# The second layer's mixer in steps between quarter blocks of its projections

**Profile.** One profiled execution on the slowest core, in us unless ns is written; L12 is line 12 of the kernel. 1 busy time (PEld: TensorE's weight loads), 2 busy tenths in 40 slices (PEclk: granted clock), 3 DMA queues, 4 the chain that ended last, 5 costly groups with the idle time before them and its releaser, 6 DMA issues.

```text
span 1749.6 us, 24541 instructions
## 1 busy us (share of the span) xinstructions
PE 1619.0 (93%) x9018; PEld 1372.9 (78%) x9018; DVE 1442.7 (82%) x1702; ACT 1119.2 (64%) x1344; POOL 98.4 (6%) x117
## 2 busy tenths in 40 slices
PE   6877999997988887699999999999999999999996
PEld 6656999996768666588888888888888888888885
DVE  5968888877574774599899899899899998998996
ACT  2464444444633522488888888888888888887885
POOL 0000000000340620000000000000000000000000
PEclk9988999999978987799999999999999999999998
DMA  9945988895411402199899899899899899998992
GB/s 348 358 164 193 317 309 305 312 320 169 143 51 51 143 2 72 55 360 379 324 361 379 318 371 378 320 364 382 313 369 373 319 372 344 356 366 316 368 375 95
DMA packets 215846, 490.53 MB, mean 280 GB/s; under 512 B 10300, under 2 KB 11816, under 8 KB 215720
## 3 DMA queue, kind: packets, MB, share of 16 engines
q1 hardware_dynamic: 213096, 482.80, 76.4%
q0 software_dynamic: 1152, 4.19, 0.6%
q10 hardware_dynamic: 1472, 1.89, 0.3%
HBM read 487.81 MB, written 1.05 MB: 279 GB/s over the span
## 4 chain that ended last, share of the span: by engine, by line
PE 79%; DVE 10%; ACT 3%; issue 3%; DMA 3%; POOL 1%; SPq 0%; DVEq 0%; ACTq 0%; POOLq 0%
PE bank L706 21%; PE bank L708 21%; PE bank L707 21%; PE bank L750 3%; PE bank L752 3%; PE bank L751 3%; PE bank L787 2%; PE bank L1120 2%; DMA ring<-in_ada_w 2%; DVE acc L1667 1%; DVE wl L1709 1%; PE bank L992 1%; DVE scratch L2156 1%; PE bank L984 1%; DMA ring<-in_even_w_in 1%
## 5 line engine op out<-in xcount | busy, mean ns | idle before, releaser
L1215 ACT ACTIVATE wh<-ring 128x1024 fp32r<-128x1024 f32 x820 | 861.9, 1060 | 351.1 <-PE bank L708 252.3
L1709 DVE TENSOR_TENSOR wl<-ring,wh 128x1024 fp32r<-128x1024 f32 x820 | 974.6, 1222 | 130.7 <-ACT wh L1215 101.6
L706 PE MATMUL bank<-wh,LH 128*128 128x512 f32 x1152 | 460.8, 400 | 21.0 <-DVE wl L1709 14.4
L708 PE MATMUL bank<-wh,LL 128*128 128x512 f32 x1152 | 452.8, 393 | 0.0
L707 PE MATMUL bank<-wl,LH 128*128 128x512 f32 x1152 | 452.5, 393 | 0.0
L706 PEld LDWEIGHTS bank<-wh,LH 128*128 128x128 f32 x1152 | 219.0, 190 | 71.8 <-DVE wl L1709 21.0
L708 PEld LDWEIGHTS bank<-wh,LL 128*128 128x128 f32 x1152 | 218.8, 190 | 47.1
L707 PEld LDWEIGHTS bank<-wl,LH 128*128 128x128 f32 x1152 | 219.3, 190 | 43.6
L706 PE MATMUL bank<-wh,actTh 128*128 128x512 f32 x560 | 218.9, 391 | 0.9 <-DVE actTl L1855 0.9
L708 PE MATMUL bank<-wh,actTl 128*128 128x512 f32 x560 | 218.0, 389 | 0.0
L707 PE MATMUL bank<-wl,actTh 128*128 128x512 f32 x560 | 218.0, 389 | 0.0
(11 more groups left out here) (255 smaller groups left out, 1261.3 us busy)
## 6 DMA issues: line engine op xcount, KB each, us to landing
ring<-in_odd_moe_w_gate SPq DMA_DIRECT2D x112, 1024.0 KB, 7.3
ring<-in_odd_moe_w_up SPq DMA_DIRECT2D x112, 1024.0 KB, 7.1
ring<-in_odd_moe_w_down SPq DMA_DIRECT2D x112, 1024.0 KB, 7.1
ring<-in_ada_w SPq DMA_DIRECT2D x48, 1024.0 KB, 6.2
ring<-in_odd_w_in SPq DMA_DIRECT2D x16, 1024.0 KB, 5.2
ring<-in_even_ffn_w_gate SPq DMA_DIRECT2D x14, 1024.0 KB, 5.3
ring<-in_even_ffn_w_up SPq DMA_DIRECT2D x14, 1024.0 KB, 5.4
ring<-in_even_ffn_w_down SPq DMA_DIRECT2D x14, 1024.0 KB, 5.7
```

Of the source, the lines that this page charges most:

```text
L706: pe.matmul(out, hi, wh[:, w, cols], start=start, stop=False)
L708: return pe.matmul(out, lo, wh[:, w, cols], start=False, stop=stop)
L1215: act.activation(wh[:, g % PARTS, :], w, ACT.Copy).then_inc(hi_ready, 1)
L1709: tt(wl[:, s, :], w, wh[:, s, :].bitcast(F32), ALU.subtract).then_inc(lo_ready, 1)
```

**Timings so far.**

| what | before |
|---|---|
| time, median of 3 runs | 1755.87 us (1751.28 to 1756.65) |
| profiled execution: its time, its span | 1751.68 us, 1749.6 us |
| TensorE busy (matmul) | 1619.0 us, 93% |
| VectorE busy | 1442.7 us, 82% |
| ScalarE busy | 1119.2 us, 64% |
| mean granted TensorE clock | 0.958 |

**Computes.**

```python
def _odd_mixer(h, w_in, conv_w, a_log, dt_bias, norm_g, w_out):
    proj = h @ w_in                       # 1024 x (4 * 1024 + 16)
    qkv, gate, beta_logit, a_logit = jnp.split(...)
    qkv = jax.nn.silu(_causal_depthwise_conv(qkv, conv_w))      # 4 taps over the tokens
    q, k, v = heads(...)                  # 8 heads of 128
    q = q * lax.rsqrt(jnp.sum(q * q, axis=-1, keepdims=True) + EPS)
    k = k * lax.rsqrt(jnp.sum(k * k, axis=-1, keepdims=True) + EPS)
    ...
    o = _chunk_gated_delta(q, k, v, g, beta).transpose(0, 2, 1, 3)
    o = o * lax.rsqrt(jnp.mean(o * o, axis=-1, keepdims=True) + EPS) * norm_g
    o = o * jax.nn.silu(gate)
    return o.reshape(bsz, seq, DN_WIDTH).astype(h.dtype) @ w_out
```

**Change tried.** The eight projections are put in the order keys of both groups, queries of group 0, values of both, queries of group 1, both gates. All but the gates are computed transposed (weights stationary, 256 tokens moving), so that channels lie on partitions as they leave. `dense` and `dense_turned` call a function after each of their four parts, and each such call issues some of the products of the chains of both groups; each group has its own buffers. Chunk pairs are handled by one instruction where there were two. The last convolution tap is applied by ScalarE on the way out of the bank, the others by VectorE, which reads the bank; beta and the squared inverse key norm enter the decay matrix by `wk`, a scale on its partitions, instead of by a row product, and values are scaled by the key norm. The output is squared, scaled and transposed for both groups at once, at the end.

```diff
+QS, KS, VS, GATES = ((0, 1), (2, 3), (4, 5), (6, 7))
+OIN = (KS[0], KS[1], QS[0], VS[0], VS[1], QS[1], GATES[0], GATES[1])
+TURN = {n: i for i, n in enumerate(OIN)}
+SQUARED = (KS[0], KS[1], QS[0], QS[1])
...
-STREAM += halves("oin", [0, 2, 4, 6, 1, 3, 5, 7]) + halves("oout", [0, 1])
+STREAM += halves("oin", OIN) + halves("oout", [0, 1])
...
-            def dense(names, tile, lhs, it=None, use=None, midway=None):
+            def dense(names, tile, lhs, it=None, use=None, between=None):
...
-                    if part == 1 and midway is not None:
-                        midway()
-
-            def dense_turned(names, tile, use=None):
+                    if between is not None:
+                        between(part)
+            def dense_turned(names, tile, use=None, between=None):
...
+            def project(n, between):
+                names = [("proj", n, i) for i in range(2)]
+                if n in GATES:
+                    dense(names, ("oin", n, 0), lhs_tile, between=between)
+                else:
+                    dense_turned(names, ("oin", n, 0), use=("h", 2) if n == OIN[0] else None, between=between)
...
-            def turn(g, r):
-                for t in range(NT):
-                    wait_emptied(pe, ("oin", g, r, t))
-                for j in range(2):
-                    transposes(("rt", g, r, j), [nat[:, t, c * P:(c + 1) * P] for c in (2 * j, 2 * j + 1) for t in range(NT)])
...
             def per_block(name, lhsT, rhs):
 
                 wait_free(pe, name)
-                for h in range(4):
-                    for rows in (top, low):
-                        mm = pe.matmul(bank(name)[rows, h * BLK:(h + 1) * BLK], lhsT(h)[rows, :], rhs(h)[rows, :], start=True, stop=True)
+                for c in range(2):
+                    for h in range(4):
+                        for rows in (top, low):
+                            at = (4 * c + h) * BLK
+                            mm = pe.matmul(bank(name)[rows, at:at + BLK], lhsT[rows, c, h, :], rhs[rows, c, h, :], start=True, stop=True)
                 signal_filled(mm, name)
...
-            for g in range(ODD_GROUPS):
-                project(g, 0, gate_logits if g == 0 else None)
-                for r in range(1, 4):
-                    project(g, r, lambda: turn(g, r - 1))
-                    if g == 0 and r == 2:
-                        decay_sums()
...
+            def level_y(g, s):
+                if s == LEVELS:
+                    wait_emptied(pe, ("dX", g, s - 1))
+                    join_blocks(("Y", g, s), low, LTx[g][top], Xb[g][top])
+                    return
+                pe.wait_ge(ct_ready, 2 * (s - 1) + g + 1)
+                wait_emptied(pe, ("x0", g) if s == 1 else ("dX", g, s - 1))
+                per_block(("Y", g, s), CTb[g], Xb[g])
+            def level_xu(g, s):
+                wait_emptied(pe, ("Y", g, s))
+                if s > 1:
+                    wait_emptied(pe, ("dU", g, s - 1))
+                per_block(("dX", g, s), Ub[g], Yb[g])
+                per_block(("dU", g, s), Yb[g], Ub[g])
...
+            def within_k0(part):
+                if part == 1:
+                    gate_logits()
+                if part == 3:
+                    decay_sums()
+            def within_k1(part):
+                if part in (1, 2):
+                    decays(part - 1)
+                if part == 3:
+                    key_products(0, 0)
+                    key_products(0, 1)
+                    square_sum(KS[0])
+            def within_q0(part):
+                if part == 1:
+                    natural_keys(0)
+                if part == 3:
+                    square_sum(KS[1])
+            def within_v0(part):
+                if part == 0:
+                    key_products(1, 0)
+                    key_products(1, 1)
+                    natural_keys(1)
+                if part == 1:
+                    turn_first(0)
+                if part == 2:
+                    level_y(0, 1)
+                    turn_first(1)
+                if part == 3:
+                    level_xu(0, 1)
+                    level_y(1, 1)
+            def within_v1(part):
+                if part % 2 == 0:
+                    s = 2 + part // 2
+                    level_y(0, s)
+                    level_xu(1, s - 1)
+                else:
+                    s = 2 + part // 2
+                    level_xu(0, s)
+                    level_y(1, s)
+                if part in (1, 2):
+                    query_products(0, part - 1)
+                if part == 3:
+                    square_sum(QS[0])
+            def within_q1(part):
+                s = 4 + part // 2
+                if part % 2 == 0:
+                    level_y(0, s)
+                    level_xu(1, s - 1)
+                else:
+                    level_xu(0, s)
+                    level_y(1, s)
+                if part in (0, 1):
+                    natural_values(0, part)
+                if part == 3:
+                    natural_values(1, 0)
+            def within_gate0(part):
+                if part == 0:
+                    level_y(0, 6)
+                    level_xu(1, 5)
+                    natural_values(1, 1)
+                if part == 1:
+                    join(0)
+                    level_y(1, 6)
+                if part == 2:
+                    join(1)
+                    first_values(0)
+                if part == 3:
+                    state(0)
+                    first_values(1)
+                    query_products(1, 0)
+            def within_gate1(part):
+                if part == 0:
+                    keys_on_state(0)
+                    state(1)
+                    query_products(1, 1)
+                if part == 1:
+                    second_values(0)
+                    keys_on_state(1)
+                    square_sum(QS[1])
...
+            project(KS[0], within_k0)
+            project(KS[1], within_k1)
+            project(QS[0], within_q0)
+            project(VS[0], within_v0)
+            project(VS[1], within_v1)
+            project(QS[1], within_q1)
+            project(GATES[0], within_gate0)
+            project(GATES[1], within_gate1)
+            second_output(1)
+            turn_output()
...
+            def last_tap(n):
+                r, g = n // 2, n % 2
+                for i in range(2):
+                    name = ("proj", n, i)
+                    wait_filled(act, name)
+                    for h in (2 * i, 2 * i + 1):
+                        col = 8 + 24 * (CONVW - 1) + 8 * r + 4 * g + h
+                        ins = act.activation(taps_of[n][:, h, :], bank(name)[:, h % 2 * TOK:(h % 2 + 1) * TOK], ACT.Copy, scale=colB[:, col:col + 1])
+                    ins.then_inc(tap_ready, 1)
+            def activate(n):
+                for i in range(2):
+                    wait_emptied(act, ("proj", n, i))
+                flat = taps_of[n].rearrange("p h t -> p (h t)")
+                tell(act.activation(flat, flat, ACT.Silu), silu_ready)
...
-                def first_tap(r):
...
+            def squares(n):
+                pool.wait_ge(silu_ready, TURN[n] + 1)
+                i = SQUARED.index(n)
+                if i:
+                    wait_filled(pool, ("ss", SQUARED[i - 1]))
+                v = taps_of[n].rearrange("p (i h) t -> p i (h t)", i=2)
+                tell(pool.tensor_tensor(sq, v, v, ALU.mult), sq_ready)
+            def inverse_norms(n):
+                wait_emptied(pool, ("ss", n))
+                link(pool.tensor_scalar(ssn[:, n, :], ssn[:, n, :], EPS, None, ALU.add))
+                tell(pool.tensor_tensor(rn[:, n, :], ssn[:, n, :], half_neg[:, 0:8], ALU.pow), rqk_ready)
+            def level_rows(g, s):
+                if s == 1:
+                    pool.wait_ge(lt_blocks_ready, g + 1)
+                else:
+                    wait_filled(pool, ("Y", g, s - 1))
+                tell(pool.tensor_tensor(CTf[g].rearrange("p (c n) -> p c n", n=BLK), LTf[g].rearrange("p (c n) -> p c n", n=BLK), row3(const("level", s * BLK, BLK), 8), ALU.mult), ct_ready)
...
+            def other_taps(n, i):
+                r, g = n // 2, n % 2
+                name = ("proj", n, i)
+                wait_filled(dve, name)
+                dve.wait_ge(tap_ready, 2 * TURN[n] + i + 1)
+                for w in range(CONVW - 2, -1, -1):
+                    back = CONVW - 1 - w
+                    for h in (2 * i, 2 * i + 1):
+                        col = 8 + 24 * w + 8 * r + 4 * g + h
+                        src = bank(name)[:, h % 2 * TOK:h % 2 * TOK + TOK - back]
+                        out = taps_of[n][:, h, back:TOK]
+                        ins = stt(out=out, in0=src, scalar=colB[:, col:col + 1], in1=out, op0=ALU.mult, op1=ALU.add)
+                    if w:
+                        link(ins)
+                    else:
+                        hand_over(ins, name)
...
+            def weigh_decays(g):
                 for c in range(2):
```

(173 more changed lines are left out.)

593 lines of the change are left out of this document (290 added, 303 removed).

**Effect.** Faster: a run takes 2.9% less time than it did.

| what | before | after |
|---|---|---|
| time, median | 1753.74 us (4 runs, 1751.28 to 1756.65) | 1703.22 us (4 runs, 1701.76 to 1706.09) |
| ratio, 95% interval | | 0.9713, 0.969 to 0.9736 |
| span of the profiled execution | 1749.6 us | 1702.0 us |
| mixer: first projection matmul to first matmul of `w_out` | 436.41 to 679.03: 242.6 us | 437.58 to 629.94: 192.4 us |
| TensorE idle in the mixer | 39.6 us | 17.0 us |

The kernel is 2.9% faster, and the mixer's 50.2 us are the whole of it: the spans differ by 47.6 us, since the mixer starts 1.2 us later and what follows takes 1.5 us more: from the first product of `w_out` to the first of the experts 57.0 instead of 56.0 us (the product with the router's weights takes 6.98 instead of 5.75 us, at a lower clock), and from there to the end 1015.1 instead of 1014.6 us.

A forecast was written before the change was run, and what follows sets the result against it. TensorE's own work was taken to bound the mixer: 180 us of products, plus a 14 us tail, less some 10 for the clock, about 184 us instead of 243. So 1755.9 becomes 1697 us, range 1676 to 1722.

The forecast's parts named there:

- The chains lie wholly on the path, and their products move between weight blocks: Second layer's mixer: 148 us of chains lie on the path; moved between weight blocks, they leave only TensorE's own work.
- Granted clock near 1 gives back some 10 us: Interleaved part of the mixer: a granted clock near 1 takes some 10 us off the sum.
- two prices beside it: Mixer chains: 960 64x64 blocks at 0.042 us, 41 us; 176 128x128 products at 0.19 us, 33 us.
- Eight projections take 89 us: Mixer projections after the change: six transposed, 96 matmuls of 0.12 us each; 89 us for all eight.
- The extra 1.5 us that the sum put on each transposed projection: Mixer projections: each of the six transposed ones takes 11.5 us instead of 10.
- the sum's 80 us for the eight projections of the kernel before: Mixer before the change: 384 matmuls of 512 columns at 0.208 us each, about 80 us.
- Other products about 17 us: Mixer, TensorE: sums of squares, decays, logits and the transposes that stay take about 17 us.
- Nothing net for VectorE: Mixer: VectorE, some 145 us of work, adds short waits in value and query blocks; nothing net allowed beyond the range.
- the rival in which VectorE misses every quarter's turn: Mixer: TensorE waits about 3 us in 32 quarters; with a low clock, 1770 us; chance of slower 0.03.
- A tail of 14 us overlaps nothing: End of the mixer: head norms and last transposes, some 14 us, overlap nothing.

**Why the prediction was right, and where its sum was off.**

**The outcome.** 1697 us was predicted with a range of 1676 to 1722, and 1703.2 measured against 1753.7 before (ratio 0.9713); faster was right, and the second layer's DeltaNet mixer as its place. The mixer was to fall from 243 to 184 us and fell from 242.6 to 192.4.

**The main cause.** TensorE no longer stands alone with one chain, that is with the dependent steps of one group of four heads, each of which waits for another engine. Its idle time in the mixer fell from 39.6 to 17.0 us, and its own work, most of it at the full clock now, from 203.0 to 175.4 us. Two changes make it so, and the runs price them. With the chains of the two groups one after another and behind the projections, all else of the rewrite kept, the kernel took 1762.5 us (ratio to before 1.0053) and the mixer 246.8 us, no better than before. With the groups side by side, still behind the projections, it took 1720.8 us and 211.1 us. With the chains between the quarters of the projections, as in the change, 1703.2 and 192.4 us. So, taken away in this order, the projections give 18.7 us of the mixer's gain and the neighbour group 35.7 us (17.5 and 41.7 us by the median times), while the merged and dropped work, alone, gives none: 4.2 us are lost against the old mixer. What it takes from TensorE (203.0 to 192.8 us of work) comes back as idle time (39.6 to 54.0 us). One group at a time between the quarters of the projections was not run, so how the two shares would come out in another order is open.

**"The chains lie wholly on the path, and their products move between weight blocks."** That step, the mechanism of the forecast, held: TensorE's idle time fell from 39.6 to 17.0 us. The forecast put the whole gain on the projections, though; with the groups side by side and nothing between the projections, 31.5 of the mixer's 50.2 us were already there.

**"Granted clock near 1 gives back some 10 us."** This term was too small, and two prices beside it too high. The forecast put 41 us for the 960 block products of 64x64 and 33 us for the 176 of 128x128, and took 10 off for the clock. They took 29.6 and 19.6 us: 25 us less instead of 10. Of these, 7 us are no gain of the change, as the same products took 66.9 us and not 74 in the kernel before; the prices had been read from pieces of the chain of waits in slow stretches. The other 17.7 us are a difference between the kernels. Their number did not change; before, they ran in stretches with a granted clock of 0.77 to 0.79, now in one of 1.00 (the clock has two levels, 1.2 and 2.4 GHz, and the share is a mean of both). In the kernel before, a product of 128x128 took 0.120 us where the clock was full and 0.234 where it was half, one of 64x64 0.033 and 0.057; some 14 of the 17.7 us are that. The Trainium skill says, in "TensorE: Matmul & The Clock Gate", section "Part 1: The HAM clock gate", that the throttled state is the default and activity releases it; the traces agree: the chains had a granted clock of 0.75 with one group alone, 0.84 with two side by side, and the levels between projections 1.00.

**"Eight projections take 89 us."** This step missed: they took 99.3. Three things make up the 10 us. The price of a natural matmul of 512 columns, 0.208 us, was too low. It came near the mean of a stretch (199 in 42 us, which is 0.211) that holds shorter transposes too; uninterrupted ones take 0.230 us (96 in 22.1 us), which is 2 us on the two gates. The price of the transposed form, 0.12 us, was right where it runs undisturbed (48 matmuls in 5.84 us, 0.122 us each), but being cut into quarters between other products costs some 0.15 us each, about 4 us together: 24 transposed matmuls take 3.05 us instead of 2.9, 12 natural ones 2.9 instead of 2.76. And some ran at the low clock, about 4 us more: after the logit products 48 matmuls took 7.24 us, behind the wait ahead of group 1's first inverse 24 took 3.9 instead of 3.05. The extra 1.5 us that the sum put on each transposed projection is 0.6 us by the undisturbed prices, and the time doesn't show it: with natural form in their place the ratio to before was 0.971, with the transposed one 0.9713. For the same reason the sum's 80 us for the eight projections of the kernel before were too few; they took 92.3.

**"Other products about 17 us."** Sums of squares, decays, logits and the transposes that stay took 23.0 us without the transposes of the tail: 64 sums of squares alone 7.1.

**"Nothing net for VectorE."** This step missed too, though VectorE's work fell further than forecast (to 137.4 us and not 145). TensorE waited 5.0 us for it ahead of group 1's first inverse; the granted clock fell to half within that wait, and the quarter projection behind it ran slow. With two of VectorE's three taps left out, 21.9 us of its work, the mixer was 8.2 us shorter. The range had room for it. Outside the tail this was TensorE's only wait of more than 1 us for another engine, so the rival in which VectorE misses every quarter's turn did not come about. Its price of 1770 us does not follow from its terms: 3 us in each of 32 quarters are 96 us, which with the forecast's 1697 make 1793.

**"A tail of 14 us overlaps nothing."** The head norms and last transposes did stand alone. They took 15.4 us, of which 10.4 are TensorE's idle time.

Together the measured mixer is 99.3 + 29.6 + 19.6 + 23.0 for the products, 14.3 for the tail's wait and transposes and 6.6 of other idle time: 192.4 us. The sum was too low for the projections, the small products and the waits outside the tail (5.0 us of them for VectorE) by 10, 6 and 7 us, and too high for the 64x64 and 128x128 products by 15. The miss of 8 us is the small difference of larger ones, so that the total came this near is in part luck; the direction and the mechanism are not.

**What to carry to other kernels.**

A dependent chain is filled by whatever stands beside it, and a second, independent chain of the same kind may do more than the long dense work: try the order of the chains before counting instructions. Merging two handovers into one saves work and can lengthen the wait; here, with one group alone, it lost as much as it saved. Price products from a stretch that holds one form alone, at the clock in which they will run: mixed in with short transposes, matmuls of 0.230 us looked like 0.21, and at half the clock the 128x128 ones cost 0.23 us instead of 0.12. Cutting a dense run into pieces of 3 us costs some 0.15 us a piece here.

**What the runs showed of the hardware.**

A VectorE instruction with both operands in SBUF took 0.69 us alone and 1.63 us while a GpSimd instruction on SBUF ran. From the timelines (start us, us): GpSimd, then VectorE, of the changed kernel, and the same two lines of VectorE in the kernel with two of VectorE's taps left out, for the other group of heads, where GpSimd had ended a fill with zeros at 484.30 us and ran nothing beside the second.

```profile
503.44 1.80 POOL L1803 TENSOR_TENSOR hT<-xn,consts 128x512 f32<-128x512 f32 x1 [11.23 <-DVE xn L2203]
```

```profile
503.43 0.69 DVE L2210 TENSOR_TENSOR grow<-xn,consts 128x512 f32<-128x512 f32 x1
504.15 1.63 DVE L2211 TENSOR_TENSOR grow<-consts,grow 128x512 f32<-128x512 f32 x1
```

```profile
484.26 0.68 DVE L2210 TENSOR_TENSOR grow<-xn,consts 128x512 f32<-128x512 f32 x1
484.97 0.69 DVE L2211 TENSOR_TENSOR grow<-consts,grow 128x512 f32<-128x512 f32 x1
```

The first VectorE instruction, which began with GpSimd's, kept its 0.69 us. The second began 1.09 us ahead of the end of GpSimd's and ended 0.54 us behind it; GpSimd's, too, took 1.80 us, where the same took 1.28 us in a quieter place. In the kernel with fewer taps the second group met GpSimd there, and the instruction took 1.67 us again. The Trainium skill describes this in "SBUF — State Buffer", section "SBUF: two separate sides", as an exclusive lock on a shared port pair; the trace agrees: the time is a wait for the other engine and then nearly the time alone. On the way to the first inverse this is 1 us for each group of heads, and in group 0 another 1.6 us, where an instruction that scales the decays took 2.31 us beside GpSimd's squares and 0.69 us alone. Convolution taps from SBUF took 0.48 us in the median before the change and 0.58 us on average: four of the 72 took 2.12 us, each beside GpSimd's squares of 1.9 to 2.2 us. From the bank they take 0.48 us, none longer.
